# Decay matrices of a gated DeltaNet layer: an added table on the gate rows and a biased Exp, in place of subtract-and-clip, Exp and mask

**Trace summary.** How to read it: one execution, slowest core, us unless ns; L and a number is a source line. 1 busy time by engine, 2 the same in 40 slices (tenths; PEclk the granted TensorE clock), 3 DMA queues, 4 the chain that set the end, 5 groups by cost and what they waited for, 6 DMA issues and landing times.

```text
span 500.4 us, 7839 instructions; the slowest of 8 cores (489.7 to 500.4 us)
## 1 busy us (share of the span) xinstructions
PE 464.3 (93%) x2887; PEld 349.6 (70%) x2887; DVE 304.3 (61%) x637; ACT 258.4 (52%) x615; POOL 186.5 (37%) x195
## 2 busy tenths in 40 slices
PE   2868999699999999999999999999999999899995
PEld 1644576478997897898889789789977776333431
DVE  1954469326786987889698697968868754100000
ACT  3614336692477468548736845865775572120211
POOL 1432200855276179257527817743740100000000
PEclk9997999899999999999999999999999999999998
DMA  7959699099523111111311111101043988999991
GB/s 198 249 135 284 187 294 346 16 299 350 192 64 86 42 43 44 42 43 44 84 44 43 42 45 41 45 1 43 0 169 108 305 282 237 324 306 318 330 360 78
DMA packets 57477, 77.10 MB, mean 154 GB/s; under 512 B 5792, under 2 KB 33632, under 8 KB 57440
## 3 DMA queue, kind: packets, MB, share of 16 engines
q1 hardware_dynamic: 57440, 76.61, 49.5%
HBM read 76.31 MB, written 0.29 MB: 153 GB/s over the span
## 4 chain that ended last, share of the span: by engine, by line
PE 67%; SPq 9%; DMA 9%; DVE 7%; issue 4%; ACT 1%; POOL 1%; DVEq 0%; ACTq 0%
PE bank L718 20%; PE bank L959 8%; DMA big<-in_ffn_w_down 6%; PE bank L952 6%; PE bank L1100 5%; SPq L535 4%; PE bank L768 3%; PE bank L730 3%; PE bank L986 3%; DVE kf L1484 2%; PE bank L877 2%; PE bank L884 2%; DMA cst<-in_shape_constants 2%; PE bank L856 2%; DVE pmat L1623 2%
## 5 line engine op out<-in xcount | busy, mean ns | idle before, releaser
L1293 ACT CAST yr<-bank 128x512 fp32r<-128x512 f32 (+1 forms) x224 | 106.5, 530 | 82.5 <-PE bank L959 82.4
L718 PE MATMUL bank<-h_hi,wlo 128*128 128x512 f32 x192 | 86.5, 450 | 10.6 <-DVE wlo L1406 9.5
L1623 DVE TENSOR_TENSOR pmat<-bank,cst 128x512 fp32r<-128x512 f32 x112 | 76.3, 682 | 13.0 <-PE bank L959 12.6
L959 PE MATMUL bank<-yr,pmat 128*128 128x256 f32 (+1 forms) x448 | 75.8, 292 | 6.6 <-DVE pmat L1623 5.9
L718 PE MATMUL bank<-h_hi,whi 128*128 128x512 f32 x192 | 76.5, 398 | 0.0
L718 PE MATMUL bank<-h_lo,whi 128*128 128x512 f32 x192 | 76.0, 396 | 0.0
L952 PEld LDWEIGHTS bank<-pmat,yr 128*128 128x128 f32 x384 | 56.1, 192 | 20.4 <-issue 9.3
L959 PEld LDWEIGHTS bank<-yr,pmat 128*128 128x128 f32 x448 | 60.4, 192 | 13.4 <-DVE pmat L1623 12.6
L679 POOL TENSOR_TENSOR wlo<-wraw,whi 128x512 fp32r<-128x512 f32 x47 | 63.6, 1353 | 3.8
L677 POOL CAST whi<-wraw 128x512 fp32r<-128x512 f32 x47 | 35.7, 759 | 74.5 <-PE bank L718 40.2
L952 PE MATMUL bank<-pmat,yr 128*128 128x128 f32 x384 | 56.9, 271 | 4.1 <-ACT yr L1293 4.1
(11 more groups left out here) (217 smaller groups left out, 744.2 us busy)
## 6 DMA issues: line engine op xcount, KB each, us to landing
big<-in_gdn_w_in SPq DMA_DIRECT2D x6, 2048.0 KB, 17.8
wraw<-in_gdn_w_in SPq DMA_DIRECT2D x23, 512.0 KB, 4.7
big<-in_gdn_w_out SPq DMA_DIRECT2D x4, 2048.0 KB, 20.7
late<-in_ffn_w_down SPq DMA_DIRECT2D x3, 2048.0 KB, 19.1
dcmat<-decay_rows SPq DMA_DIRECT2D x8, 512.0 KB, 4.2
late<-in_ffn_w_gate SPq DMA_DIRECT2D x2, 2048.0 KB, 13.7
late<-in_ffn_w_up SPq DMA_DIRECT2D x2, 2048.0 KB, 18.5
big<-in_ffn_w_gate SPq DMA_DIRECT2D x2, 2048.0 KB, 18.6
```

The costliest lines, as they stand in the source:

```text
L718: mm = nc.tensor.matmul(bank[stream_bank(st)][:, :], w[m % RING][:, k % HALF, :], r[:, k, :], start=(k == 0 and j == 0), stop=(k == KD - 1 ...
L959: mm = nc.tensor.matmul(dst, pmat[:, a, t, :], src, start=True, stop=True)
L1293: op = nc.scalar.copy(yr[:, a, 2 * hf:2 * hf + 2, lo_half:hi_half, :], pair[:, :, lo_half:hi_half, :])
L1623: nc.vector.tensor_tensor(pmat[:, a, :, :], b4[a][:, :, :], over_tiles(LEVEL0 + i), ALU.mult).then_inc(pm_done, 1)
```

**Starting point.**

- median of 3 runs: 504.26 us (502.9 to 522.02)
- span of the profiled execution, slowest core: 500.4 us (cores 489.7 to 500.4)
- PE busy: 464.3 us (93%)
- DVE busy: 304.3 us (61%)
- ACT busy: 258.4 us (52%)
- POOL busy: 186.5 us (37%)
- share of the last chain: PE 67%, SP queue 9%, DMA 9%, DVE 7%, ACT 1%, POOL 1%
- DMA: 77.10 MB, mean 154 GB/s

**Reference program.**

```python
gc = jnp.cumsum(_to_chunks(g, n), axis=-1)          # log decays, g < 0, summed within a chunk
incl = jnp.tril(jnp.ones((CHUNK, CHUNK), dtype=bool))
strict = jnp.tril(jnp.ones((CHUNK, CHUNK), dtype=bool), -1)
decay = jnp.exp(jnp.where(incl, gc[..., :, None] - gc[..., None, :], -jnp.inf))
L = jnp.where(strict, jnp.einsum('bnhid,bnhjd->bnhij', k_beta, kc) * decay, 0.0)
sol = lax.linalg.triangular_solve(L + eye, rhs, left_side=True, lower=True, unit_diagonal=True)
```

**Change tried.** The table `STRICT` (1 above the diagonal, 0 elsewhere) becomes `UNSEEN`: 0 where the row's index is below the column's, -1e30 elsewhere. It is added to the rows as soon as they have landed (two operations of 128 x 512, on POOL, or on DVE for group 0), and the Exp takes minus the token's own sum as its bias, one instruction of 128 columns for each head and chunk. The masked places give Exp of about -1e30, which is 0. The clip at 0 isn't needed any more, since the places where it acted are masked ahead of Exp. The negated sums are made once, by one small DVE operation, in the place of `K_G`.

The Exps of a group are spread over halves 6 to 9, two to each (`DECAY_HALF` 6, `DECAY_TILES` 2), instead of one each at halves 7 and 8. DVE's `times_decay` waits for the Exp itself. Core of the diff:

```diff
-DECAY_HALF = 7
+DECAY_HALF = 6
+DECAY_TILES = 2
...
-    tabs = [eye, (row <= col).astype(np.float32), (row < col).astype(np.float32),
+    tabs = [eye, (row <= col).astype(np.float32), np.where(row < col, 0, NEVER).astype(np.float32),
...
-        def exponents(engine, ops, g):
+        def mask_rows(engine, ops, g):
 
             engine.wait_ge(rows_in, 16 * (g + 1))
             ops.tensor_copy(qhat[g % 3][:, :, :], dcmat[:, :, NT - 1, last_own]).then_inc(qrow_copied, 1)
             engine.wait_ge(qrow_copied, g + 1)
             for a in range(2):
-                for t in range(NT):
-                    op = ops.tensor_scalar(dcmat[:, a, t, :], dcmat[:, a, t, :], gates[:, K_GC, 2 * g + a, t:t + 1], 0.0,
-                                           ALU.subtract, ALU.min)
-                op.then_inc(arg_done, 1)
-
-        def mask_decay(engine, ops, g):
-
-            for a in range(2):
-                engine.wait_ge(dexp_done, g * 2 + a + 1)
-                ops.tensor_tensor(dcmat[:, a, :, :], dcmat[:, a, :, :], over_tiles(STRICT), ALU.mult).then_inc(dc_done, 1)
+                ops.tensor_tensor(dcmat[:, a, :, :], dcmat[:, a, :, :], over_tiles(UNSEEN), ALU.add).then_inc(arg_done, 1)
...
                 if g > 0 and part == 2:
-                    exponents(pool, nc.gpsimd, g)
-                elif g > 0 and part == 3:
-                    mask_decay(pool, nc.gpsimd, g)
+                    mask_rows(pool, nc.gpsimd, g)
...
-            def decay(g, a):
+            def decay(g, a, first):
 
-                if a == 0:
+                if a == 0 and first == 0:
                     act.wait_ge(qrow_copied, g + 1)
                     nc.scalar.activation(qhat[g % 3][:, :, :], qhat[g % 3][:, :, :], ACT.Exp).then_inc(egrow_done, 1)
                 act.wait_ge(arg_done, g * 2 + a + 1)
-                nc.scalar.activation(dcmat[:, a, :, :], dcmat[:, a, :, :], ACT.Exp).then_inc(dexp_done, 1)
+                for t in range(first, first + DECAY_TILES):
+                    op = nc.scalar.activation(dcmat[:, a, t, :], dcmat[:, a, t, :], ACT.Exp, bias=gates[:, K_NEG_GC, 2 * g + a, t:t + 1])
+                if first + DECAY_TILES == NT:
+                    op.then_inc(dexp_done, 1)
...
-                    if DECAY_HALF <= n < DECAY_HALF + 2 and not is_last:
-                        decay(g + 1, n - DECAY_HALF)
+                    part = n - DECAY_HALF
+                    if 0 <= part < 2 * NT // DECAY_TILES and not is_last:
+                        decay(g + 1, part * DECAY_TILES // NT, part * DECAY_TILES % NT)
...
+            nc.vector.tensor_scalar(flat[K_NEG_GC], flat[K_GC], -1.0, None, ALU.mult).then_inc(gate_dve, 1)
...
                 for a in range(2):
-                    dve.wait_ge(dc_done, g * 2 + a + 1)
+                    dve.wait_ge(dexp_done, g * 2 + a + 1)
...
-            exponents(dve, nc.vector, 0)
+            dve.wait_ge(const_in, 16)
+            mask_rows(dve, nc.vector, 0)
             column_factors(0)
-            dve.wait_ge(const_in, 16)
-            mask_decay(dve, nc.vector, 0)
             times_decay(0)
```

More of the change, by code:

```diff
@@ L55 @@
 NL = len(LEVELS)
-IDENT, INCL, STRICT, PAIR = range(4)
+IDENT, INCL, UNSEEN, PAIR = range(4)
 LEVEL0 = 4
@@ L62 @@
 K_G, K_GC, K_NEG_EGC, K_DEC, K_EGL, K_BETA = range(6)
+K_NEG_GC = K_G
+NEVER = -1e30
 FFN_CHUNKS = [(c, min(COLS, FFN - c)) for c in range(0, FFN, COLS)]
@@ L445, in build @@
         kdec_done = sem("kdec_done")
-        dc_done = sem("dc_done")
         dg_done = sem("dg_done")
@@ L1239, in _ @@
             take_keys(0)
+            act.wait_ge(gate_dve, 10)
             for a in range(2):
-                decay(0, a)
+                for first in range(0, NT, DECAY_TILES):
+                    decay(0, a, first)
             key_length(0)
@@ L1470, in _ @@
                                     ALU.subtract).then_inc(gate_dve, 1)
+            nc.vector.tensor_scalar(flat[K_NEG_GC], flat[K_GC], -1.0, None, ALU.mult).then_inc(gate_dve, 1)
             evac_kv(0, 1)
             dve.wait_ge(gate_act, 7)
-            dve.wait_ge(gate_dve, 9)
+            dve.wait_ge(gate_dve, 10)
             def convolve(g, j, tile, acc, first_st, step, done, per_round, at):
```

**Effect.** New time over old: 0.9905, so faster.

The kernel with the change takes 498.32 us (median of 5 runs, 496.87 to 498.65); the kernel before, run beside it, takes 503.54 (median of 5). The ratio is 0.9905, with a 95% interval of 0.9876 to 0.9934: about 4.8 us less, between 3.3 and 6.2. The ratio takes only runs in which no die ran slower than the other at a lower granted clock, the medians take all. The forecast was 2.5 us less: the time is inside the stated range of 496 to 508 and the sign is right, but the size is about half of what was measured, and 498.32 lies in the stretch that the prediction gave to rival A (495 to 499.5), not in that of the forecast (499.5 to 503). The profiled execution spans 496.5 us on its slowest core (core 4) against 500.4 before.

What follows compares the result with a forecast made beforehand. The prediction took TensorE's chain as the bound, held at each pass's end by DVE's late `pmat`. Six groups' 1.5 us plus 1.0 at the start made 2.5 us less, 501.8 us, range 496 to 508.

Steps and rivals of the forecast that it cites:

- rival A: Middle of a pass costs nothing because POOL's short subtracts also held DVE; each group gains 1.0 us: 497.3 us, chance 0.20.
- End of the pass: Halves 9 to 13: POOL's `wlo` and `kdec` leave DVE's `kf` products, so half 13 begins 1.0 us earlier.
- Half 13 waits for ACT's copy of half 11: Pass end: ACT's last Exp part adds 0.55 us, the copy ends at 237.62, half 13 begins near 237.7.
- Middle of the pass: Halves 3 to 9: POOL's additions and `wlo` hold four DVE products, 3.0 us in all; half 9 begins 0.75 us late.
- Exp with a bias: On ACT: eight Exp of 128 columns, 0.27 us each as `vn`, replace two of 512; 1.1 us becomes 2.2.
- The sum of a group: One steady pass: 1.0 us won at the end less 0.75 lost in the middle, 0.25 gained; six groups 1.5.
- signs of being wrong: Pass of 41.6 or 43.5 us, half 13 still waiting for DVE, or group 1's rows landing at another time.
- Group 0: Start of the kernel: ACT sets the pace after group 1's rows land; transposes behind half 13 begin 1.0 us earlier.
- The term of the first inversion: Group 0: TensorE's 1.23 us wait for `amat` goes, but is not kept, since TensorE then waits for group 1's rows.
- The tail: Behind the groups: weight loads are released by TensorE's and POOL's progress, so all shift together, with no gain of its own.
- B: DVE in halves 3 to 7: half 9 up to 2.4 us late, 1.4 lost per group: 511.7 us, chance 0.18.
- C: ACT takes DVE's place at the pass end, or half 9 is 1.0 us late; groups give 0: 503.3 us, chance 0.17.

Runs made afterwards that it cites:

- e1: Changed kernel with eight operations of the old subtracts' form put back on POOL, on a spare tile nobody reads: 507.1 us, ratio 1.0018.
- e6: Changed kernel with the four parts of the Exps one half earlier (halves 5 to 8) in groups 1 to 6: 500.17 us, ratio 0.9863.
- e7: Changed kernel with the DMA of group 1's rows ahead of two 512 KB weight tiles: 500.24 us, ratio 0.9863.
- e11: Changed kernel with POOL's copy and additions behind unit 3 instead of unit 2, same edit as e5, run again: 502.19 us, ratio 0.9908.
- e3: Changed kernel with the first SwiGLU weight load held until group 7's keys have had their SiLU: 501.4 us, ratio 0.9897.
- e5: Changed kernel with POOL's copy and additions behind unit 3 instead of unit 2: 501.84 us, ratio 0.991.
- e8: Changed kernel with the edits of e5, e6 and e7 together: 495.28 us, ratio 0.9777.
- e2: Changed kernel with the additions cut to one column per chunk and Exp of a constant, output not the layer's: one run, 499.68 us.
- e9: The changed kernel again, unaltered, beside the kernel before on another chip: 501.37 us, ratio 0.9914.

**Why the prediction was right in direction and half in size.**

**End of the pass: right.** The step "the two `wlo` and `kdec` are gone from there" is in the rows: `kf` at 0.74 (232.60), `kdec` over at 229.81. "Half 13 waits for ACT's copy of half 11" is in the rows too. From half 9 to half 13 the prediction gives 7.0 us (237.7 less 230.72), the trace 7.09. e1 brings the held `kf` product back with POOL's time alone, e6 takes the named obstacle away.

**Middle of the pass: right in place and near in size, for this pass.** The four held products are there (1.54, 1.18, 1.23 and 1.35 us: 2.3 us more than 0.74 each, 3.0 forecast). The 2.06 us that the prediction gives a half are those of halves 4 to 6; from half 7 to half 9 it is 2.16 each. In group 3 of core 4 half 9 begins 19.35 us behind half 0, where it took 18.76: 0.59 us late, 0.75 forecast. Net, half 0 to half 13 is 26.44 for 26.73, a gain of 0.29 where 0.25 was forecast.

**Exp with a bias: right.** ACT in group 0 of core 4, a pair and the copy behind it:

```profile
91.02 0.69 ACT L1219 ACTIVATE dcmat<-dcmat,gates 128x128 f32<-128x128 f32 x2 [1.03 <-POOL dcmat L511]
91.62 1.05 ACT L1289 CAST yr<-bank 128x512 fp32r<-128x512 f32 x2
```

The pair hands on after 0.60 us, 0.30 each, near the 0.27 taken from `vn`; ahead of a table load it hands on only when it has ended, after 0.73. The other prices considered, 0.39 and 0.54 apart, fall. The Trainium skill ("ScalarE: Activation LUTs", section "What ACT_TABLE_LOAD costs"), by whose figures the estimate was 0.29, agrees with these rows.

**The sum of a group: this is the term that was mis-sized.** "Six groups: 1.5 us" measured 3.64 on the mean. Two things are in the difference. First, one landing time of the rows was replayed, that of the slowest core, and taken for all passes. The middle costs its 0.7 us in some passes and nothing in others. POOL and DVE on core 5 and on core 4, both in group 4:

```profile
251.35 0.40 POOL L508 COPY qhat<-dcmat 128x128 f32<-128x128 f32 x1 [8.74 <-DMA dcmat<-decay_rows]
251.83 2.98 POOL L511 TENSOR_TENSOR dcmat<-dcmat,cst 128x512 f32<-128x512 f32 x2
```

```profile
250.86 0.74 DVE L1482 SCALAR_TENSOR_TENSOR va<-raw,cw,va 128x512 f32<-128x512 f32 x1
```

```profile
258.31 0.29 POOL L508 COPY qhat<-dcmat 128x128 f32<-128x128 f32 x1 [7.64 <-DMA dcmat<-decay_rows]
258.68 2.98 POOL L511 TENSOR_TENSOR dcmat<-dcmat,cst 128x512 f32<-128x512 f32 x2
```

```profile
258.93 1.59 DVE L1482 SCALAR_TENSOR_TENSOR va<-raw,cw,va 128x512 f32<-128x512 f32 x1
```

The pass of core 5 began at 242.85 and that of core 4 at 250.92, so the additions begin 8.98 us into the one and 7.76 into the other. In the later case the product of half 3 is already running and takes 0.74; in the earlier one it is held to 1.59. The pass of core 5 takes 41.66 us, that of core 4 42.28. The start of the additions parts the two kinds without exception: of the 120 passes behind the first in the three profiles of the change, all 76 in which it comes up to 8.02 us into the pass take 42.1 us or more, and all 44 in which it comes from 8.03 on take 41.6 to 41.7. In the 76, half 9 begins 19.46 us behind half 0 on the mean, 0.69 late; in the 44, 18.77, as before. So the long kind wins 0.23 us a pass on 42.57, near the 0.25 forecast, and the short kind 0.92, near the 1.0 of an end that wins against a middle that costs nothing. Passes of 41.6 stand among the prediction's own signs of being wrong; the slowest core of the first profile, whose like was replayed, has none. Of the 24 first passes 18 are short too. Second, the fallen clock wasn't priced. Fourteen passes of 144 at 1.55 us each are 0.9 us for each core (14 x 1.55 / 24). That leaves 2.7 us for the passes proper, 0.46 a pass instead of 0.25.

**Group 0: the place right, the size over.** "1.0 us" is 0.63 on the slowest core (from the `qhat` copy to the transposes at L963 17.84 us, 18.47 before) and 0.20 on the mean of 24 (rows landed to group 1). The prediction has ACT's last copy begin at 106.5 and the transposes 0.7 behind it; the rows have 106.29 and 107.20 here, 0.91 apart, and had 1.29 (106.88 and 108.17 in the earlier trace rows). The wait moved by one half as forecast, to before half 9, with the same low clock behind it (core 4):

```profile
92.82 1.08 PE L943 MATMUL bank<-pmat,yr 128*128 128x128 f32 x4 [4.06 <-ACT yr L1289]
```

```profile
92.80:95.30 2.50, 2.48 (x12) 2.09 (x14) 0.33 (x1) 2.47 (x5) 2.38 (x3) 0.50 0.00 0
```

The term of the first inversion, "that goes, but it is not kept", held as far as it goes: TensorE's wait for `amat` is 0.77 us instead of 1.23 and the later wait for group 1's rows takes up what was won. e7 shows that this landing is what counts. (The 0.45 us by which the rows land earlier in the table is within the spread of the cores.)

**The tail: open.** "All shift together" gave 0; the mean is 1.1 us shorter. The profiles of before spread from 68.2 to 70.1 us there and those of the change from 67.8 to 68.4. e1, with passes as long as before, has 68.3, e11, with shorter ones, 69.6, and e3 doesn't settle the share of the early load. The waits are for the last weights, and it is mostly late cores that have them: in the nine profiles from the other chips than that of e5 to e8, the 28 cores that begin the SwiGLU before 427 us take 68.05 us from there on the mean, the 44 later ones 69.22. The change brings the cores there some 4 us earlier (425.8 us on the mean for 430.1), which would fit. Whether it makes the waits rarer, or the three pairs of profiles fell out so, isn't settled.

**The rivals.** A (the middle costs nothing, 497.3) was 1.0 us from the measured time, nearer than the forecast's 501.8, and the time fell into its stretch. What it says of the middle holds in the 44 short passes, but not for its reason. Its mechanism, short subtracts holding DVE as well, fell twice: e1's `va` products take 0.74 us within a run of them (in four profiles, those of before and e1, 402 of 474 products inside such runs take under 0.78, none over 0.89), and in the long passes the middle does cost (864 ns for 1127 in e2). The rule of the Trainium skill ("SBUF — State Buffer", section "SBUF: two separate sides"), a port pair locked by either engine for a whole instruction, is borne out here by POOL's two-input operations against DVE's products; by POOL's subtracts of 128 columns it is not, and there the measurement decides. B (slower) fell: the held products fall into step with POOL, as argued. C (ACT binds) is right on the engine and not on the price.

**What to carry to other kernels.**

Taking work off an engine that bounds nothing can still pay, by what its operations hold elsewhere: look where its freed time moves the rest of its queue, and ask there what has room. Then place the additions and each small batch of new work on purpose; here the Exps one half earlier won 2.9 us in the passes and one unit later for the additions 1.5 to 2.1, where the change had won 3.6, and it took both with the earlier rows (e8) to stand clear of the change in the time. And price a pass on several cores or at several landing times: a replay of one phase gave the right mechanism and half the sum.

**What the runs showed that was not expected.**

- The clock of TensorE falls behind some waits of 0.98 us and not behind others of the same length: 14 of 144 passes, 1.55 us each. Taking away the short wait of every pass was worth 0.9 us on top of its length, by this count.
- Whether a held DVE product costs the pass anything turns on a few hundredths of a microsecond: additions up to 8.02 us into the pass make it 42.1 us or more, additions from 8.03 on 41.65.
- The last stretch, where cores wait for the last SwiGLU weights, takes 67.8 to 73.7 us, and not by what the passes took: e11 wins 1.6 us in the passes over e9 and has 1.3 more behind them. A gain far from the end has to be looked for by stages, on all cores.
- A POOL operation with one SBUF tensor, a column and a constant runs beside DVE's products without holding them, and takes 0.8 to 0.9 us there itself (7.17 us for eight); one with two tensors of 512 columns holds them. Whether it is the second tensor or the number of columns that counts, no run here separates.
